# A hybrid decoder block: squares added in pairs, eight gelus in one block, a shared last scaling

## What was changed

For norms B and F, VectorE adds the squares of tiles 2k and 2k+1 (`paB`, `paF`), and one matmul takes the sum; so each of these norms has four matmuls in place of eight. The eight gelus of chunk 0 stand together at planned time 76.6. In chunk 0 the last steps of each recurrence (`ln2`, `st1`, `exp3`, `st2`) stand earlier, and the squares of the next chunk's input later. For the last chunk ScalarE multiplies each tile by its gain after squaring it (`gain`); then VectorE scales five tiles and GpSimd three, and each tile is stored by itself.

```diff
+FIN_G = (2, 5, 7)
+FIN_V = (0, 1, 3, 4, 6)
...
-        put(70.0 + 0.7 * k, "gelu", 0, k)
+        put(76.6 + 0.01 * k, "gelu", 0, k)
...
-                    put(end + 3.3, "ssF", s, i - 56)
+                    if s == NC - 1:
+                        put(end + 0.05, "gain", s, i - 56)
+                    if i % 2:
+                        put(end + 3.3 - 1.2, "paF", s, i - 56)
+                        put(end + 3.3, "ssF", s, i - 56)
...
-                put(u + 1.05, "ln2", c, i)
-                put(u + 1.05, "st1", c, i)
-                put(u + 5.7, "exp3", c, i)
-                put(u + 6.2, "st2", c, i)
+                put(u + 0.05, "ln2", c, i)
+                put(u + 0.05, "st1", c, i)
+                put(u + 3.4, "exp3", c, i)
+                put(u + 5.7, "st2", c, i)
...
-                        put(u + 8.7 + 0.9 * k, "sqA", c + 1, k)
-                        put(u + 11.2 + 0.9 * k, "ssA", c + 1, k)
-                    put(u + 20.2, "rsA", c + 1, 0)
+                        put(u + 12.5 + 0.5 * k, "sqA", c + 1, k)
+                        put(u + 15.5 + 0.9 * k, "ssA", c + 1, k)
+                    put(u + 23.2, "rsA", c + 1, 0)
...
-                put(end + 2.6, "ssB", c, i)
+                if i % 2:
+                    put(end + 2.6 - 0.6, "paB", c, i)
+                    put(end + 2.6 + 0.6, "ssB", c, i)
...
-                if k % 2:
+                if s == NC - 1:
+                    put(base + 6.6 + 0.9 * k, "store1", s, k)
+                elif k % 2:
                     put(base + 6.6 + 0.9 * k, "store", s, k // 2)
...
+                    if kind in PAIRS:
+                        e.wait_ge(v_pa, PA_NO[PAIRS[kind], c, i] + 1)
+                    else:
+                        e.wait_ge(a_sq, n + 1)
+                    e.matmul(bank[:], lhsT=mean1024[:], rhs=sq[n % NSQ][:], start=(i == (kind in PAIRS)), stop=(i == 7)).then_inc(p_ss, 1)
...
+                    elif kind in PAIRS.values():
+                        n = SQ_NO["ss" + kind[2:], c, i]
+                        e.wait_ge(a_sq, n + 1)
+                        first, second = sq[(n - 1) % NSQ][:], sq[n % NSQ][:]
+                        e.tensor_tensor(out=second, in0=first, in1=second, op=ALU.add).then_inc(v_pa, 1)
...
+                    elif kind == "fin" and c == NC - 1:
+                        if i in FIN_V:
+                            e.wait_ge(a_rsF, 2 * c + 2)
+                            e.wait_ge(a_gain, i + 1)
+                            e.tensor_tensor(out=xs, in0=xs, in1=rsF[:], op=ALU.mult).then_inc(v_fin, 1)
```

More of the change, by code:

```diff
@@ L169, in program_order @@
             elif kind == "xr" and c == 0:
-                put(end - 0.7, "pre", c, i)
+                put(end - 1.7, "pre", c, i)
                 put(end + 0.2, "xh", c, i)
@@ L221, in program_order @@
                             put(end + 9.3 + 1.7 * k, "sqA", c + 1, k)
-                            put(end + 11.5 + 1.7 * k, "ssA", c + 1, k)
+                            put(end + 11.2 + 1.7 * k, "ssA", c + 1, k)
                         put(end + 26.0, "rsA", c + 1, 0)
@@ L228, in program_order @@
                 put(end + 1.55, "cv", c, i)
-                put(end + 1.5, "hsA", c, i)
+                put(end + 0.05, "hsA", c, i)
                 put(end + 3.9, "ctap", c, i)
@@ L248, in program_order @@
                 if i == 7:
-                    put(end + 0.1, "ldO", c, 0)
+                    put(end + 0.05, "ldO", c, 0)
                     put(end + 4.0, "rsB", c, 0)
@@ L272 @@
 SQUARES = {"sqA": "ssA", "sqB": "ssB", "sqF": "ssF", "sqR": "ssR"}
+PAIRS = {"ssB": "paB", "ssF": "paF"}
 SQ_NO = {(SQUARES[kind], c, i): n for n, (kind, c, i) in enumerate(p for p in PLAN if p[0] in SQUARES)}
-assert list(SQ_NO) == [p for p in PLAN if p[0] in SQUARES.values()]
+SQ_STEP = list(SQ_NO)
+PA_NO = {p: n for n, p in enumerate(p for p in PLAN if p[0] in PAIRS.values())}
+SS_NO = {p: n for n, p in enumerate(p for p in PLAN if p[0] in SQUARES.values())}
+assert [p for p in SQ_STEP if p[0] not in PAIRS or p[2] % 2] == list(SS_NO)
+assert all(SQ_NO[p] % 2 == p[2] % 2 and SQ_STEP[SQ_NO[p] ^ 1] == (p[0], p[1], p[2] ^ 1) for p in SQ_STEP if p[0] in PAIRS)
 def build():
@@ L352, in build @@
         a_gc, a_rl = sem("a_gc"), sem("a_rl")
+        a_gain = sem("a_gain")
         v_hnA, v_hnB, v_tap, v_st = sem("v_hnA"), sem("v_hnB"), sem("v_tap"), sem("v_st")
@@ L356, in build @@
         v_gcp, v_t0 = sem("v_gcp"), sem("v_t0")
+        v_pa = sem("v_pa")
         v_wo, v_z, v_add, v_fin = sem("v_wo"), sem("v_z"), sem("v_add"), sem("v_fin")
         g_pre, g_his, g_hst, g_y = sem("g_pre"), sem("g_his"), sem("g_hst"), sem("g_y")
-        g_prA, g_hsA = sem("g_prA"), sem("g_hsA")
+        g_prA, g_hsA, g_fin = sem("g_prA"), sem("g_hsA"), sem("g_fin")
         def mix_in(n):
@@ L456, in _ @@
                         e.dma_start(out=y_d[c][:, 2 * i:2 * i + 2, :], in_=X[c % 3][:, 2 * i:2 * i + 2, :]).then_inc(d_y[c % 3][i], 16)
+                    elif kind == "store1":
+                        if i in FIN_G:
+                            e.wait_ge(g_fin, 1 + FIN_G.index(i))
+                        else:
+                            e.wait_ge(v_fin, 8 * c + 1 + FIN_V.index(i))
+                        e.dma_start(out=y_d[c][:, i, :], in_=X[c % 3][:, i, :]).then_inc(d_y[c % 3][i // 2], 16)
                 for b in range(3):
                     for m in range(4):
-                        e.wait_ge(d_y[b][m], 16 * len(range(b, NC, 3)))
+                        e.wait_ge(d_y[b][m], 16 * (len(range(b, NC, 3)) + (b == (NC - 1) % 3)))
             @block.tensor
@@ L483, in add_square @@
                     n = SQ_NO[kind, c, i]
-                    e.wait_ge(a_sq, n + 1)
-                    e.matmul(bank[:], lhsT=mean1024[:], rhs=sq[n % NSQ][:], start=(i == 0), stop=(i == 7)).then_inc(p_ss, 1)
+                    if kind in PAIRS:
+                        e.wait_ge(v_pa, PA_NO[PAIRS[kind], c, i] + 1)
+                    else:
+                        e.wait_ge(a_sq, n + 1)
+                    e.matmul(bank[:], lhsT=mean1024[:], rhs=sq[n % NSQ][:], start=(i == (kind in PAIRS)), stop=(i == 7)).then_inc(p_ss, 1)
                 e.wait_ge(g_set, 1)
@@ L493, in _ @@
                     elif kind == "ssB":
-                        if i == 0:
+                        if i == 1:
                             e.wait_ge(a_rsR, 2 * c + 1)
@@ L601, in square @@
                     if n >= NSQ:
-                        e.wait_ge(p_ss, n + 1 - NSQ)
+                        last = SQ_STEP[n - NSQ]
+                        if last[0] in PAIRS and last[2] % 2 == 0:
+                            e.wait_ge(v_pa, PA_NO[PAIRS[last[0]], last[1], last[2] + 1] + 1)
+                        else:
+                            e.wait_ge(p_ss, SS_NO[last] + 1)
                     act(sq[n % NSQ][:], src, AF.Square).then_inc(a_sq, 1)
@@ L623, in _ @@
                         square(kind, c, i, X[c % 3][:, i, :])
+                    elif kind == "gain":
+                        xs = X[c % 3][:, i, :]
+                        e.wait_ge(v_add, 32 * c + 24 + i + 1)
+                        act(xs, xs, AF.Copy, scale=pv[:, PV_GFIN + i:PV_GFIN + i + 1]).then_inc(a_gain, 1)
                     elif kind == "sqR":
@@ L632, in _ @@
                     elif kind == "rsA":
-                        e.wait_ge(p_ss, SQ_NO["ssA", c, 7] + 1)
+                        e.wait_ge(p_ss, SS_NO["ssA", c, 7] + 1)
                         if c >= 3:
@@ L639, in _ @@
                     elif kind == "rsB":
-                        e.wait_ge(p_ss, SQ_NO["ssB", c, 7] + 1)
+                        e.wait_ge(p_ss, SS_NO["ssB", c, 7] + 1)
                         e.wait_ge(v_ysC, 4 * c + 4)
@@ L643, in _ @@
                     elif kind == "rsF":
-                        e.wait_ge(p_ss, SQ_NO["ssF", c, 7] + 1)
+                        e.wait_ge(p_ss, SS_NO["ssF", c, 7] + 1)
                         e.wait_ge(v_hnA, 8 * min(c + 3, NC))
@@ L649, in _ @@
                     elif kind == "rsR":
-                        e.wait_ge(p_ss, SQ_NO["ssR", c, 7] + 1)
+                        e.wait_ge(p_ss, SS_NO["ssR", c, 7] + 1)
                         if c > 0:
@@ L927, in _ @@
                         e.tensor_copy(out=histA[:, i, :], in_=cvh[:, 512:514]).then_inc(g_hsA, 1)
+                    elif kind == "fin" and c == NC - 1 and i in FIN_G:
+                        xs = X[c % 3][:, i, :]
+                        e.wait_ge(a_rsF, 2 * c + 2)
+                        e.wait_ge(a_gain, i + 1)
+                        e.tensor_tensor(out=xs, in0=xs, in1=rsF[:], op=ALU.mult).then_inc(g_fin, 1)
     return nc
```

## What the kernel has to compute

```python
def rmsnorm(x, g):
    return x * rsqrt(mean(x * x, axis=-1) + EPS) * g

def reference(x, ...):
    h = rmsnorm(x, norm_mix_g)
    gate_b, gate_c, v, x_r, g = split(h @ w_in)             # 512, 512, 512, 1024, 1024 columns
    y_conv = gate_b * causal_dwconv(gate_c * v, conv_w)     # 3 taps
    xr = causal_dwconv(x_r, rnn_conv_w) + rnn_conv_b        # 4 taps
    y_rnn = rg_lru(xr, w_a, b_a, w_x, b_x, lam) * gelu(g)   # sigmoids, exp, scan along the tokens
    y = concat(rmsnorm(y_conv, g_norm_conv), rmsnorm(y_rnn, g_norm_rnn))
    x = x + y @ w_out
    z = square(relu(rmsnorm(x, norm_mlp_g) @ w_mlp_in))
    x = x + z @ w_mlp_out
    return rmsnorm(x, final_norm_g)
```

## Baseline

| | us |
|---|---|
| time, median of 3 runs (lowest) | 1695.75 (1695.01) |
| profiled execution, its time; span of the slowest core | 1696.4; 1694.7 |
| TensorE matmul busy | 1556.1 (92%) |
| VectorE, ScalarE, GpSimd busy | 1013.2 (60%), 884.2 (52%), 178.6 (11%) |
| one stretch of 200 us, 730 to 930: TensorE, VectorE, ScalarE busy | 190.48, 124.39, 109.74 |
| stretch 98 to 128: TensorE, ScalarE busy; DMA share | 12.64, 25.24; 1.02 |
| stretch 270 to 310: TensorE busy; DMA share | 32.20; 1.01 |
| one GpSimd multiply of two 128x512 float32 tiles, mean | 1.427 |

### Its profile

The page is one execution under the profiler, slowest core; times in us unless marked ns, Lnnn a source line. Parts: engine busy times, 40 slices in busy tenths (PEclk is TensorE's granted clock), DMA queues, the critical chain, the costliest instruction groups (busy, mean ns, idle before and its releaser), DMA issues.

```text
span 1694.7 us, 24724 instructions; the slowest of 8 cores (1683.8 to 1694.7 us)
## 1 busy us (share of the span) xinstructions
PE 1556.1 (92%) x6931; PEld 689.2 (41%) x7072; DVE 1013.2 (60%) x1430; ACT 884.2 (52%) x1505; POOL 178.6 (11%) x354
## 2 busy tenths in 40 slices
PE   5829999899999999999999999999999999999997
PEld 1304434344344443444444443444434444344443
DVE  3844666537665476845667476663766547674444
ACT  3783666237662566535664366724766256643212
POOL 1130122001110011100110011100111001110000
PEclk9959999999999999999999999999999999999999
DMA  8998799846343462336532474334633445241632
GB/s 182 204 239 224 221 199 201 222 152 233 137 149 143 156 248 100 143 131 206 193 125 100 149 248 150 113 112 163 230 132 148 154 150 195 100 150 50 224 125 99
DMA packets 43043, 279.53 MB, mean 165 GB/s; under 512 B 4896, under 2 KB 4896, under 8 KB 13088
## 3 DMA queue, kind: packets, MB, share of 16 engines
q1 hardware_dynamic: 39168, 250.68, 41.5%
q0 software_dynamic: 3744, 27.26, 10.4%
HBM read 261.15 MB, written 44.04 MB: 180 GB/s over the span
## 4 chain that ended last, share of the span: by engine, by line
PE 51%; ACT 14%; DVE 13%; issue 12%; DMA 5%; POOL 3%; ACTq 1%; DVEq 1%; SPq 0%; another core or an unknown queue 0%; POOLq 0%
PE bank L579 15%; PE bank L591 14%; PE bank L556 10%; PE bank L524 9%; ACT s_tr L597 5%; DVE s_acc L739 4%; DMA s_fring<-wf 3%; POOL s_gl L917 3%; DVE s_acc L792 2%; ACT s_rt L597 2%; PE bank L485 2%; DVE s_z L841 2%; ACT s_a L597 2%; DVE s_ti L788 1%; DMA s_mring<-ws 1%
## 5 line engine op out<-in xcount | busy, mean ns | idle before, releaser
L591 PE MATMUL bank<-s_z,s_fring 128*128 128x512 bf16 x1997 | 473.9, 381 | 26.8 <-DVE s_z L841 17.0
L579 PE MATMUL bank<-s_hTb,s_fring 128*128 128x512 bf16 x2006 | 464.6, 379 | 9.8 <-DVE s_x L847 6.9
L524 PE MATMUL bank<-s_hTa,s_mring 128*128 128x512 bf16 x1639 | 392.5, 381 | 15.6 <-DMA s_mring<-wf 10.5
L841 DVE TENSOR_TENSOR s_z<-s_rt 128x512 bf16<-128x512 f32 x256 | 196.8, 782 | 237.1 <-ACT s_rt L597 237.0
L591 PEld LDWEIGHTS bank<-s_z,s_fring 128*128 128x128 bf16 x2048 | 200.3, 98 | 276.5 <-issue 45.4
L597 ACT ACTIVATE s_sq<-s_x 128x512 bf16<-128x512 f32 x200 | 123.7, 626 | 350.2 <-DVE s_x L832 216.3
L579 PEld LDWEIGHTS bank<-s_hTb,s_fring 128*128 128x128 bf16 x2048 | 198.7, 98 | 249.9 <-issue 15.0
L847 DVE TENSOR_TENSOR s_x<-bank,s_x 128x512 f32<-128x512 f32 x256 | 171.6, 685 | 177.4 <-PE bank L591 172.5
L524 PEld LDWEIGHTS bank<-s_hTa,s_mring 128*128 128x128 bf16 x1664 | 162.7, 98 | 215.3 <-issue 25.6
L597 ACT ACTIVATE s_rt<-bank 128x512 f32<-128x512 f32 x256 | 150.0, 589 | 123.9 <-PE bank L579 100.3
L556 PE MATMUL bank<-s_ybf,s_mring 128*128 128x512 bf16 x691 | 164.1, 384 | 6.1 <-DMA s_mring<-ws 5.4
(11 more groups left out here) (70 smaller groups left out, 1147.2 us busy)
## 6 DMA issues: line engine op xcount, KB each, us to landing
s_fring<-ws SPq DMA_DIRECT2D x112, 1024.0 KB, 6.2
s_mring<-ws SPq DMA_DIRECT2D x68, 1024.0 KB, 6.5
s_fring<-wf POOLq DMA_DIRECT2D x22, 1024.0 KB, 19.9
ws<-s_fring SPq DMA_DIRECT2D x22, 1024.0 KB, 13.9
s_x<-x SPq DMA_DIRECT2D x32, 512.0 KB, 10.4
y<-s_x SPq DMA_DIRECT2D x32, 512.0 KB, 5.6
s_mring<-wf POOLq DMA_DIRECT2D x4, 1024.0 KB, 30.6
ws<-s_mring SPq DMA_DIRECT2D x4, 1024.0 KB, 36.7
```

What stands on the lines that cost most here:

```text
L524: mm = e.matmul(win_bank(c, n)[:], lhsT=wv[:, k, k0:k0 + 128], rhs=hTa[:, k, :], start=(k == 0), stop=(k == 7))
L579: mm = e.matmul(bank[:], lhsT=wv[:, k, f0:f0 + 128], rhs=hTb[:, k, :], start=(k == 0), stop=(k == 7))
L591: mm = e.matmul(bank[:], lhsT=wv[:, f % 4, j * 128:(j + 1) * 128], rhs=zb[:, f, :], start=(f == 0), stop=(f == 7))
L841: e.tensor_tensor(out=zb[:, i % 8, :], in0=rt[n % NRT][:], in1=rt[n % NRT][:], op=ALU.mult).then_inc(v_z, 1)
```

## Expected

TensorE was taken to bound the middle, ScalarE chunk 0 before its output projection. Gains of 12.5 (pairs), 4 (chunk 0) and 1 us (end) sum to 17.5 off 1695.75: 1678 us, between 1671 and 1687.

## On the chip

The edit hardly moved the run time (-0.48%).

The kernel after the change takes 1688.87 us (median of 7 runs, lowest 1686.73), against 1697.26 us before in the same comparisons. The ratio is 0.9952, 95% interval [0.9935, 0.9969]: by it 8.1 us less, where 17.5 were forecast, and the time is outside the forecast range of 1671 to 1687.

What follows compares the result with a forecast made beforehand.

Steps and rivals of the forecast that it cites:

- Pairs: Norms B and F, eight chunks: 64 matmuls of 0.22 us leave TensorE's stream, 14.1 us, counted as 12.5 us gained.
- their sums are due about when the squares were: Norms B and F: VectorE's 64 added sums come about when the squares did, so TensorE waits little; 12.5 us counted.
- The rival for a slower kernel: Matmuls wait on ScalarE and VectorE with two square buffers: 64 times 0.4 us, 26 us lost, 1704; no own chance given.
- Chunk 0: Before chunk 0's output projection, bound by ScalarE: one gelu block saves four table loads, 5.1 us, counted as 4 us.
- the earlier exponential would pay for the input squares: Chunk 0: the earlier last exponential roughly offsets the input squares now following the recurrence; no separate size given.
- The four table loads: Chunk 0, ScalarE: split gelus cost six table loads of 1.28 us, one block two; four fewer, 5.1 us.
- hand-back: Stage 1: chunk 0's earlier start may be lost waiting for output weights (5.42 us before); 5.1 us counted as 4.
- The end: Last chunk's scalings and stores: 1.1 us less and a shorter last store, against 0.5 us more; 1 us gain counted.
- The pair's add: At the end, VectorE's add between the last square and its matmul costs about 0.5 us more.
- The scalings: At the end: eight in 5.39 us become five on VectorE, 3.4 us, beside three on GpSimd, 4.3 us; 1.1 us less.
- shorter last store: At the kernel's end, the last store becomes shorter; no separate size, within the 1 us counted for the end.

## Afterwards

### Why the prediction was wrong

The main cause of the measured gain is the matmuls on squares that were taken out of TensorE's stream: a kernel with only the pairs, and all else as before, took 1687.8 us, ratio to before 0.9941 [0.9924, 0.9959], and the whole change 0.9952 [0.9935, 0.9969]. The other two parts add nothing that the times show: a kernel with only the edits of chunk 0 took 0.9993 [0.9973, 1.0013] of the time before, and the end became 2.7 us longer.

- **Pairs: right mechanism, the waits mis-sized.** The prediction took 64 matmuls of 0.22 us off the stream, 14.1 us, and left 1.6 us for new waits. The 64 matmuls are gone (7008 weight loads, 7072 before), 13.8 us at 0.216. The waits cost 5.1 us: 0.46 in each of stages 1 to 6, 1.83 in stage 7 (which lost three matmuls, 0.65 us, and grew by 1.18) and 0.46 in the last chunk's MLP. That leaves 8.7 us in the stream; with the pairs alone the median span of the eight cores went from 1690.0 to 1681.7 us, 8.3 less, after 0.5 lost at the end. The step that failed is "their sums are due about when the squares were": the add takes 0.42 us, but it stands in VectorE's order behind work that waits for other engines. In a later stage its square was ready at 929.24 us and it began at 931.07. With the last sum of norm B placed eight matmuls later the wait was gone: the stretch from a stage's output projections to the last weight load of its MLP took 35.61 us instead of 36.07 in each of stages 1 to 6. The kernel's ratio to before was then 0.9925 [0.9904, 0.9947], which overlaps the [0.9935, 0.9969] of the change, so only the trace shows this gain.
- **The rival for a slower kernel did not happen.** It had TensorE wait 0.4 us for each of the 64 sums. It waited for ten of them, 5.6 us of idle time in all, 2.1 of it for the very last.
- **Chunk 0: 4 us were counted, and by the runs between nothing and 2.6 came.** The stretch from the last input projection to the first output projection became 0.9 us shorter (44.52 and 43.64). With only the edits of chunk 0 the ratio was 0.9993, from 4.6 us less to 2.2 more; one of the ten runs, at 1710.34 us, makes that interval wide, and the other nine are 2.6 us below the kernel before on the mean. Put on top of the pairs (the whole change but for its new end) they changed the time by nothing, 1687.76 us against 1687.81. The step that failed is that the earlier exponential would pay for the input squares of the next chunk, which now follow the recurrence. The four table loads did go (two of 1.28 us instead of six), but ahead of them ScalarE now stood idle for 2.50 us, waiting for a step of VectorE's, and the exponential behind the last load started 3.4 us sooner, not 5.1. The norm of the recurrence came 4.1 us sooner and the output projection only 1.2 (0.4 of both because this core's input projections ended sooner), with six input squares between them where two were. With these squares put back alone, the projection started 2.0 us sooner (41.68 us after the last input projection instead of 43.64). That still did not move the kernel's time (0.9952 again, give or take 3 us), and why stays open. The prediction named a hand-back to the wait for the next chunk's output weights and priced it at 1 us. On the four cores that start late, one of each neighbouring pair, this wait was 4.6 us on the mean with the squares back and 3.4 after the change, but 5.3 in another kernel with the same chunk 0 as the change, and 4.2 before; so the runs neither show the hand-back nor rule it out.
- **The end: the sign was wrong.** 1 us less was counted, and 2.7 more came: 13.00 to 15.70 us from the last weight load of the MLP. The pair's add was right, 0.5 counted and 0.53 measured. The scalings were priced as if VectorE and GpSimd ran side by side at their own speeds, 3.4 and 4.3 us. They do not: a multiply of VectorE took 0.69 us with GpSimd idle, and three of the five took 1.75 us beside the multiplies of GpSimd, which themselves took 1.71 us (1.427 counted). With all eight on VectorE they took 4.91 us instead of 6.30 for five, and the end 13.46 us. Of the 2.7 us, 0.5 are the add, 0.9 the longer scalings (6.30 instead of 5.39) and 1.2 the time from the last scaling to the end of the span (4.41 instead of 3.22). The "shorter last store" saved nothing: with all eight scalings on VectorE that time was 3.56 us with a store for each tile and 3.23 with one for two tiles. The Trainium skill, page "SBUF — State Buffer", section "Who interferes with whom", says that a VectorE instruction with two inputs in SBUF contends with a GpSimd instruction that reads SBUF. The trace agrees, with 1.75 us against 0.69 us for the same instruction.

Added up: 17.5 us forecast were 12.5 + 4 + 1. Measured in the traces they are 8.7 in the stream, 0.9 in the stretch of chunk 0, and 2.7 lost at the end, 7 us; the times say 8.1, with 5.3 to 11 inside the interval.

### What to carry to other kernels

Work that moves to an engine with idle time is priced at its place in that engine's queue, by what the instruction ahead of it waits for, and the consumer's place is then moved by as much. Before two engines share a loop over the same memory, look in the trace for one instruction of the first with and without the second beside it. A gain at the start of a kernel has to be followed through the next wait for a transfer to the end, on the cores that end last, and in more than one profile: here 2 us gained in chunk 0 could not be found again in the time.

### What the runs showed of the hardware

- VectorE's multiply of two float32 tiles in SBUF took 0.69 us alone (eight of eight) and 1.75 us while GpSimd multiplied (three of five); GpSimd's took 1.71 us beside it. The two went in step: VectorE's second to fourth began at 1678.90, 1680.58 and 1682.25 us, 1.68 us apart, and GpSimd's three at 1678.33, 1680.07 and 1681.74. VectorE's last, begun after these had ended, took 0.68 us again.
- In all eight profiles one core of each neighbouring pair starts its first projection 0.9 to 3.9 us after the other (22.1 and 25.0 us on the mean before the change) and ends 4 to 15 us later; in each the longest wait for the output weights in stage 1 is on one of these cores, and so is the slowest core. A change of 2 us at the start or the end is hardly seen in the time: the interval of the whole change's ratio is 5.8 us wide. The Trainium skill, page "HBM Reference", section "Specifications (TRN2)", says that the two cores of a pair share the bandwidth of their memory domain. The runs show the two classes of cores and not their cause.
- TensorE, busy for 6.20 of the 20 us from 78 to 98, was granted 0.50 of its clock, 1.2 GHz, in the 30 us behind them, as before the change, and there a matmul on squares took 0.58 us instead of 0.38. Windows of core 6 after the change (busy us and count of TensorE's matmuls and loads, VectorE, ScalarE, GpSimd, then the granted clock, the DMA share and GB/s):

```profile
78.00:98.00 20.00, 6.20 (x27) 2.29 (x24) 14.13 (x20) 16.57 (x28) 5.91 (x12) 0.70 1.02 203
98.00:128.00 30.00, 13.21 (x26) 2.92 (x28) 14.72 (x19) 23.65 (x42) 8.80 (x10) 0.50 1.02 277
128.00:152.00 24.00, 23.89 (x105) 10.65 (x106) 12.52 (x20) 5.32 (x9) 1.54 (x3) 0.95 0.72 217
```
